# Holding the embedding-gate weight loads of a two-layer hybrid decoder trunk behind the last expert scatter

## What was changed

Before the first of the four gate-weight loads of a layer, SyncE waits until all 16 scatters of the layer's expert results have landed. The load of the embedding projection's weights ahead of it is not held.

```diff
                 n = m0 + 3 * EXPERTS
                 over_sp(sp, l)
                 while n < first[f"pgate{l}"] + 4:
+                    if n == first[f"pgate{l}"]:
+                        for q in range(2):
+                            sp.wait_ge(y_stored[q], 16 * STEPS * (l + 1))
                     load(n)
                     n += 1
```

## The computation

```python
h = x
for i in range(DEPTH):                                   # DEPTH = 2
    a = rmsnorm(h, norm_mix[i])
    ...                                                  # mixer, output projection
    h = h + mix
    m = rmsnorm(h, norm_ffn[i]).reshape(B * S, D)
    # 32 SwiGLU experts of width 256, each token goes to two of them
    h = h + hierarchical_moe(m, moe_w_coarse[i], ..., moe_w_down[i]).reshape(B, S, D)
    gate = jax.nn.sigmoid(rmsnorm(h, ple_norm[i]) @ ple_w_gate[i])   # (512,1024) @ (1024,1024)
    h = h + gate * (p[i] @ ple_w_proj[i])                            # (512,256) @ (256,1024)
return h
```

## Where the time went without the edit

| what | value |
|---|---|
| time, median of 3 runs | 1250.21 us (1250.1 to 1257.17) |
| the profiled execution's own time | 1253.38 us |
| its span | 1251.6 us |
| PE busy | 1078.3 us (86%) |
| DVE / ACT / POOL busy | 360.2 / 224.4 / 135.0 us |
| PE's share of the chain that ended last | 59% |
| DMA's share, and that of SyncE's queue | 15% and 15% |
| gate products (L1743), 256 matmuls | 113.0 us busy, 2.9 us idle before them |

### One profiled run, no edit

The page is one execution under the profiler, slowest core; times in us unless marked ns, Lnnn a source line. Parts: engine busy times, 40 slices in busy tenths (PEclk is TensorE's granted clock), DMA queues, the critical chain, the costliest instruction groups (busy, mean ns, idle before and its releaser), DMA issues.

```text
span 1251.6 us, 13878 instructions
## 1 busy us (share of the span) xinstructions
PE 1078.3 (86%) x5406; PEld 577.0 (46%) x5406; DVE 360.2 (29%) x758; ACT 224.4 (18%) x516; POOL 135.0 (11%) x152
## 2 busy tenths in 40 slices
PE   6999989997598887778998999999579877777798
PEld 3434457543355444443444644344345444444343
DVE  2032347314521111111432313332543111111242
ACT  4121033112000000001433122331200000000230
POOL 9110030000211111100000000100031110110000
PEclk9999999898799999999999999999879999999999
DMA  9821110005499999997813231600559999999611
GB/s 297 277 85 67 68 68 1 1 17 202 166 404 418 417 416 417 416 412 257 288 49 134 101 100 45 167 1 17 201 200 418 418 418 417 417 417 405 247 51 51
DMA packets 74264, 280.47 MB, mean 224 GB/s; under 512 B 11192, under 2 KB 14504, under 8 KB 56808
## 3 DMA queue, kind: packets, MB, share of 16 engines
q1 hardware_dynamic: 59512, 247.80, 51.1%
q0 software_dynamic: 10304, 17.86, 4.1%
q10 hardware_dynamic: 4400, 14.16, 3.0%
HBM read 272.37 MB, written 24.18 MB: 237 GB/s over the span
## 4 chain that ended last, share of the span: by engine, by line
PE 59%; DMA 15%; SPq 15%; DVE 5%; ACT 3%; issue 2%; ACTq 0%; POOLq 0%; DVEq 0%
SPq L1881 14%; PE psum_banks L601 11%; DMA ring<-in_moe_w_up_dram 10%; PE psum_banks L1743 9%; PE psum_banks L1448 7%; PE psum_banks L538 4%; PE psum_banks L967 4%; PE psum_banks L833 4%; PE psum_banks L1474 4%; PE psum_banks L825 3%; PE psum_banks L844 2%; DMA ring<-in_moe_w_down_dram 2%; PE psum_banks L513 1%; PE psum_banks L317 1%; DMA y_rows<-work,y_row 1%
## 5 line engine op out<-in xcount | busy, mean ns | idle before, releaser
L1448 PE MATMUL psum_banks<-ring,work 128*64 128x256 f32 x2048 | 245.4, 396 | 66.4 <-DMA ring<-in_moe_w_up_dram 45.7
L1448 PEld LDWEIGHTS psum_banks<-ring,work 128*64 128x64 f32 x2048 | 169.5, 143 | 152.9 <-issue 99.8
L601 PE MATMUL psum_banks<-ring,aT 128*128 128x512 f32 x320 | 138.3, 593 | 0.9 <-DMA ring<-in_even_w_in_dram 0.9
L1474 PE MATMUL psum_banks<-ring,work 128*64 128x512 f32 x512 | 116.9, 597 | 9.2 <-DMA ring<-in_moe_w_down_dram 5.6
L1743 PE MATMUL psum_banks<-ring,aT 128*128 128x512 f32 x256 | 113.0, 600 | 2.9 <-ACT aT L434 2.9
L1410 POOL DMA_INDIRECT aT<-x_rows,x_row x32 | 41.3, 1291 | 507.0 <-PE psum_banks L1399 251.6
L601 PEld LDWEIGHTS psum_banks<-ring,aT 128*128 128x128 f32 x320 | 60.4, 190 | 76.1 <-issue 76.1
L1491 DVE TENSOR_TENSOR work<-work,psum_banks 128x256 f32<-128x256 f32 x32 | 13.5, 421 | 274.4 <-ACT work L1510 274.4
L1510 ACT ACTIVATE work<-psum_banks 128x256 f32<-128x256 f32 x32 | 12.3, 384 | 365.3 <-PE psum_banks L1448 365.3
L1743 PEld LDWEIGHTS psum_banks<-ring,aT 128*128 128x128 f32 x256 | 48.6, 192 | 61.8 <-issue 61.8
L1474 PEld LDWEIGHTS psum_banks<-ring,work 128*64 128x64 f32 x512 | 37.4, 136 | 68.2 <-issue 56.4
(11 more groups left out here) (287 smaller groups left out, 1042.9 us busy)
## 6 DMA issues: line engine op xcount, KB each, us to landing
ring<-in_moe_w_gate_dram SPq DMA_DIRECT2D x64, 1024.0 KB, 23.9
ring<-in_moe_w_up_dram SPq DMA_DIRECT2D x64, 1024.0 KB, 24.3
ring<-in_moe_w_down_dram SPq DMA_DIRECT2D x64, 1024.0 KB, 24.4
ring<-in_even_w_in_dram SPq DMA_DIRECT2D x10, 1024.0 KB, 18.2
ring<-in_ple_w_gate_dram SPq DMA_DIRECT2D x8, 1024.0 KB, 19.0
work<-y_rows ACTq DMA_DIRECT2D x8, 1024.0 KB, 4.8
ring<-in_odd_w_in_dram SPq DMA_DIRECT2D x7, 1024.0 KB, 11.8
ring<-in_even_w_out_dram SPq DMA_DIRECT2D x4, 1024.0 KB, 11.6
```

What stands on the lines that cost most here:

```text
L601: last = pe.matmul(PS[:, m % 4, :], aT[:, c, P * t:P * (t + 1)], slot(n0 + 2 * b + c // 4, 4)[:, c % 4, :], start=(c == 0), stop=(c == KC ...
L1448: last = pe.matmul(PS[CAP * e:CAP * (e + 1), 4, FE * part:FE * (part + 1)], xT[:, q, c, CAP * e:CAP * (e + 1)], slot(ns[2 * part + e], KC) ...
L1474: last = pe.matmul(PS[CAP * e:CAP * (e + 1), 6 + n, :], hidT[:, q, f, CAP * e:CAP * (e + 1)], slot(ns[4 + e], 2)[:, f, HALF * n:HALF * (n ...
```

## A guess before measuring

The bound was taken as a chain of last scatter, row reload, residual add, norm, transposes and gate product on TensorE. Sum: 1250.2 + 11 (late starts) + 2 (low clock) - 1 (expert loads) = 1262 us, range 1253 to 1269.

## Timing with the edit

New time over old: 1.0104, so slower.

The kernel with the change takes 1267.45 us (median of four runs, 1265.93 to 1272.07), against 1252.74 us for the kernel before (1250.1 to 1257.17, its earlier runs included). The ratio is 1.0104, with a 95% interval of 1.0076 to 1.0131: slower by about 13 us. The profiled span went from 1251.6 to 1264.2 us.

What follows compares the result with a forecast made beforehand.

Steps and rivals of the forecast that it cites:

- The slack of the gate weights: End of each layer's expert stage: gate-load queues nearly drained by 580, first gate matmul at 598.09, so some 18 us slack.
- The landing of the weights under the change: After the last scatter: 6.3 MB at about 400 GB/s, 15.7 us, plus 2.2 us latency make 602.2; gate start near 603.6.
- the third reload of rows as half inside the crowd: Reloads beside the held gate weights: the third joins before 602.2 and can take up to 2.6 us more, 604.8.
- That the change can hardly speed the scatter: Last scatter of a layer: 6.57 us over an almost idle DMA, 6.50 us beside traffic, so hardly any gain.
- 5.5 us lost per layer: First gate matmul, awaiting all four weight tiles: starts near 603.6 where it started at 598.09, 5.5 us lost.
- The low clock after the longer idle: TensorE idles longer before the gate matmuls; 2 us added for a low clock.
- The 1 us that the expert loads might give back: Expert loads no longer have gate weights at their heels, which may give back 1 us.
- 11 us for the two starts: Gate matmul starts of both layers: the 5.5 us loss in layer 0 recurs in layer 1, 11 us together.

## Review

### Why the prediction was right, and where its steps were off

The forecast was slower by 12 us, 1262 us from 1250.2; the measured ratio of 1.0104 is 13 us. The chances stood at 0.52 for a change within 1% and 0.45 for slower by more; the measured 1.04%, with an interval of 0.76% to 1.31%, lies on that border.

The main cause is that all four gate-weight tiles, 4.2 MB, land some 21 us after the last scatter, and TensorE awaits all four ahead of its first gate product, while everything else that this product needs is there 5.7 us earlier in layer 0 and 5.4 us earlier in layer 1 (TensorE idles 7.1 and 6.9 us behind its transposes, of which 1.4 us are the copy of their results). With only that wait taken apart into two waits for two tiles, the change otherwise kept, the ratio to the kernel before was 0.998; with only half of the tiles held it was 0.998; with the hold opened one scatter earlier it was 0.9983. No run here showed a cost of the hold itself.

- The slack of the gate weights, read as some 18 us because the DMA rates were low from 580 on: right in kind, too large. The last gate tile landed at 586.3 us in layer 0 and 1175.3 in layer 1, 11.8 and 11.7 us ahead of the first gate product. No term of the forecast's sum used the 18 us.
- The landing of the weights under the change, as bytes over 400 GB/s plus a latency: right in mechanism, short in size. The prediction put the first gate product 19.4 us after the scatter's landing (603.6 - 584.24); it came 21.5 and 21.7 us after. It counted the third reload of rows as half inside the crowd, and all of it was: 7.3 MB went through before the weights were in, 18.4 us at 400 GB/s, and with 2.2 us of latency that is 20.6 us.
- That the change can hardly speed the scatter: wrong. The scatter took 3.51 and 3.17 us where it had taken 6.57 and 6.50. The step that failed was to read a rate of 82 to 124 GB/s as an almost idle DMA. The stream of gate weights was still draining from a few engines: half of the last tile's 16 increments were in by 579.7 us and the last came at 586.3, and the scatter, issued at 577.67, landed at 584.24 between them. With the hold opened one scatter earlier, so that weights streamed beside the last scatter again, it took 6.74 us.
- These two errors, 3.1 to 3.3 us and 2.1 to 2.3 us per layer, partly cancel: 5.5 us lost per layer were forecast and 4.5 measured.
- The low clock after the longer idle: right in direction, 2 us forecast and 3.8 us measured (7.10 to 9.87 us and 8.80 to 9.80 us for the first groups). Only about half of it goes away with the long wait for the weights: with that wait taken apart the first groups still took 8.96 and 8.95 us, 2.0 us more than before together. With the change, and also with the wait taken apart, TensorE idled some 4.0 us ahead of the transposes, against 0.9 and 2.6 us before; that this idle time is what the other half comes from is likely, but no run shows it by itself.
- The 1 us that the expert loads might give back: not to be seen. The last down product of the experts, where a layer's tail begins, started 1.5 us earlier in layer 0 and 7.1 us later in layer 1, of which 5.8 us are layer 0's balance (7.3 us lost in its tail, less the 1.5). The 1.5 us say nothing, for ahead of this product all kernels here do the same, and it began between 570.91 and 576.79 us in them.

So the sum came close partly by luck: 11 us for the two starts were 9.1, 2 us of clock were 3.8, and the 1 us back was not there.

Mean rates over windows of 10 us, of the kernel after (columns: window, length, busy us and count of PE, weight loads, DVE, ACT and POOL, then the granted clock of TensorE, the DMA share and GB/s), show the clock at the tail of layer 1:

```profile
1180.00:1190.00 10.00, 6.07 (x15) 2.37 (x13) 3.48 (x4) 3.75 (x7) 0.00 (x0) 1.00 1.02 403
1190.00:1200.00 10.00, 3.14 (x10) 2.13 (x11) 4.08 (x5) 3.51 (x9) 0.00 (x0) 0.52 1.00 376
1200.00:1210.00 10.00, 10.00 (x26) 4.62 (x25) 0.72 (x2) 0.72 (x3) 0.00 (x0) 0.80 0.04 16
```

TensorE idled for 3.95 us up to 1190.01. It is then busy for 3.14 of the 10 us from 1190 to 1200, and the mean granted clock there is 0.52 of full speed, which is nearly all at the lower of its two levels, 1.2 GHz. The 16 products that start at 1198.56 take 9.80 us; a group at full clock takes 6.87 us. The Trainium skill, "TensorE: Matmul & The Clock Gate", section "What's actually happening", names half rate as the state of an idle engine and activity as what lifts it; these windows agree.

Why no variant was faster, though the scatter got 3 us shorter in some: with weights beside the reload, the first reload grows from 4.8 us to between 6.3 and 6.8 us, and TensorE, which now finishes the embedding projection in one piece, stands idle ahead of the transposes and starts the gate products at a low clock. With the gate loads cut to 32 KB the first gate product began 2.7 us earlier than in the kernel before, and its group ended 0.2 us later. From the start of the last down product to the end of that group, both layers together, it was 67.1 us before and 79.9 us with the change; 67.7 us with the wait taken apart, 68.1 us with half of the tiles held and 67.5 us with the hold opened one scatter earlier.

### What to carry to other kernels

A load can be held for free as long as the hold opens early enough for its bytes, and for all that will share the engines with it, to land ahead of its first use: count megabytes behind the gate, not waits. Where a consumer awaits several tiles together, a late load costs the landing of the last one; waiting for two tiles where they are first used, and for the other two where those are, took the loss away here. And a shorter step on the chain is worth little if TensorE spends the time idle and then starts at a low clock.

### What the runs showed of the hardware that was not expected

A scatter of 0.25 MB took 3.2 to 3.6 us with no gate stream beside it, or with only half of it, and 6.5 to 6.7 us behind the whole, even where the mean busy share of the 16 engines was down to one to three tenths. In a full stream the 16 increments of one transfer lie far apart: those of one 1 MB expert tile in layer 0 before the change came from 541.6 to 556.6 us.

The first reload of 1 MB on another queue grew only from 4.8 us to between 6.3 and 6.7 us beside 4.2 MB of weights issued from the same moment on. The third, issued at 591.17 us, 4 us after the last of the gate loads had been handed over (579.70 + 7.15), landed at 598.7, ahead of the last gate tile at 600.7. The Trainium skill, "DMA: Bandwidth & Descriptors", section "Queues, rings and completion order", has each engine take turns between the queues it has work for, packet by packet; that the later reload overtook the weights agrees.
